# A feed-forward matrix computed by seven block products in place of eight (Strassen's form)

**Trace summary.** How to read it: one execution, slowest core, us unless ns; L and a number is a source line. 1 busy time by engine, 2 the same in 40 slices (tenths; PEclk the granted TensorE clock), 3 DMA queues, 4 the chain that set the end, 5 groups by cost and what they waited for, 6 DMA issues and landing times.

```text
span 1020.5 us, 21085 instructions
## 1 busy us (share of the span) xinstructions
PE 996.2 (98%) x8342; PEld 973.0 (95%) x8342; DVE 604.6 (59%) x904; ACT 418.5 (41%) x698; POOL 155.4 (15%) x228
## 2 busy tenths in 40 slices
PE   7799999999999999999999999999999999999998
PEld 7799999999999999989989999999999999999998
DVE  5366879988977979889735545644422234442221
ACT  5112234644643554464823544445421124542221
POOL 6300010331241141036200222200000000000110
PEclk9989999999999999999999999999999999999999
DMA  7923586688589488556655223544443434444442
GB/s 204 108 83 102 170 273 231 218 251 282 174 238 327 129 244 305 171 143 187 181 171 178 82 86 103 166 144 135 133 146 125 152 124 140 138 134 145 145 144 73
DMA packets 174127, 170.53 MB, mean 167 GB/s; under 512 B 8660, under 2 KB 163620, under 8 KB 171349
## 3 DMA queue, kind: packets, MB, share of 16 engines
q1 hardware_dynamic: 163016, 137.50, 42.4%
q0 software_dynamic: 11040, 32.05, 12.8%
HBM read 160.17 MB, written 64.86 MB: 220 GB/s over the span
## 4 chain that ended last, share of the span: by engine, by line
PE 78%; DVE 9%; DMA 6%; ACT 4%; issue 2%; SPq 0%; ACTq 0%; DVEq 0%
PE ps L702 71%; DMA w_raw<-in_w_in_dram 6%; DVE w_low L1350 3%; DVE conv L1243 2%; ACT w_high L1047 2%; PE ps L642 2%; PE ps L629 1%; PE ps L616 1%; PE ps L591 1%; PE ps L620 1%; DMA x_tok<-in_x_prompt_dram 1%; PE ps L598 1%; PE ps L831 1%; DVE xn_tok L1375 1%; DVE k L1267 0%
## 5 line engine op out<-in xcount | busy, mean ns | idle before, releaser
L1350 DVE TENSOR_TENSOR w_low<-w_raw,w_high 128x1024 fp32r<-128x1024 f32 x152 | 194.5, 1281 | 326.9 <-ACT w_high L1047 326.8
L1047 ACT ACTIVATE w_high<-w_raw 128x1024 fp32r<-128x1024 f32 x152 | 160.9, 1058 | 454.8 <-PE ps L702 398.7
L702 PE MATMUL ps<-x_high,w_high 128*128 128x260 f32 x1600 | 331.8, 287 | 10.3 <-DVE w_low L1350 8.5
L702 PE MATMUL ps<-x_high,w_low 128*128 128x260 f32 x1600 | 325.7, 284 | 0.0
L702 PE MATMUL ps<-x_low,w_high 128*128 128x260 f32 x1600 | 325.2, 283 | 0.0
L702 PEld LDWEIGHTS ps<-x_high,w_high 128*128 128x128 f32 x1600 | 248.5, 189 | 15.6 <-DVE w_low L1350 7.8
L702 PEld LDWEIGHTS ps<-x_high,w_low 128*128 128x128 f32 x1600 | 248.5, 189 | 0.0
L702 PEld LDWEIGHTS ps<-x_low,w_high 128*128 128x128 f32 x1600 | 248.2, 189 | 0.0
L1243 DVE SCALAR_TENSOR_TENSOR conv<-u_in,chan,conv 128x512 f32<-128x512 f32 x240 | 163.4, 744 | 0.2
L702 PE MATMUL ps<-hid_high,w_high 128*128 128x260 f32 x512 | 103.6, 284 | 0.0
L702 PE MATMUL ps<-hid_high,w_low 128*128 128x260 f32 x512 | 103.1, 283 | 0.0
(11 more groups left out here) (246 smaller groups left out, 1060.8 us busy)
## 6 DMA issues: line engine op xcount, KB each, us to landing
w_raw<-in_w_in_dram SPq DMA_DIRECT2D x68, 512.0 KB, 5.0
w_raw<-in_w_ff_dram SPq DMA_DIRECT2D x64, 512.0 KB, 4.0
out_dram<-in_cache_v_dram SPq DMA_DIRECT2D x64, 256.0 KB, 6.3
out_dram<-in_cache_k_dram SPq DMA_DIRECT2D x64, 256.0 KB, 4.0
out_dram<-in_cache_k_dram SPq DMA_DIRECT2D x8, 1022.0 KB, 6.9
out_dram<-in_cache_v_dram SPq DMA_DIRECT2D x8, 1022.0 KB, 11.1
k<-in_cache_k_dram POOLq DMA_DIRECT2D x8, 512.0 KB, 9.3
q<-new_qkv POOLq DMA_DIRECT2D x8, 512.0 KB, 8.8
```

The source lines that it names most:

```text
L702: mm = pe.matmul(out[:, h, :], w[:, k, n0:n0 + P], x[:, k0 + k, h * HT:(h + 1) * HT], start=(first and k == 0 and n == 0), stop=(last and ...
L1047: act.activation(w_high[a % 2][:, :, :], w_raw[a % 2][:, :, :], ACT.Copy).then_inc(cast_done, 1)
L1350: dve.tensor_tensor(w_low[a % 2][:, :, :], w_raw[a % 2][:, :, :], w_high[a % 2][:, :, :].bitcast(F32), ALU.subtract).then_inc(split_done, 1)
```

**Old kernel.**

- time, three runs: 1020.69, 1024.75, 1025.66 us (median 1024.75)
- the profiled execution: 1022.29 us, span 1020.5 us, granted TensorE clock 0.995
- TensorE busy: 996.2 us (98%), 8,342 matmuls
- weight loads of TensorE busy: 973.0 us (95%)
- VectorE busy: 604.6 us (59%)
- ScalarE busy: 418.5 us (41%)
- GpSimd busy: 155.4 us (15%)
- the chain that ended last: TensorE 78%, VectorE 9%, DMA 6%, ScalarE 4%

**Reference program.**

```python
def mixer_outputs(x, attn_outs, attn_lses, u_ext, gates, ...):
    ...
    merged = jax.nn.sigmoid(g_a) * a + jax.nn.sigmoid(g_c) * c
    h = x + merged @ w_o                                   # 1024 -> 1024
    hn = rmsnorm(h, norm2_g)
    return h + jnp.square(jax.nn.relu(hn @ w_ff1)) @ w_ff2 # 1024 -> 4096 -> 1024

# the convolution of the sampled tokens also reads 30 state rows for each:
u_ext = jnp.concatenate([state_conv[l], u], axis=1)        # state_conv (8, 30, 1024)
```

**Patch.** A job is a block of 1,024 hidden by 256 output channels of the second matrix; there are 16, two ("parts") to each group of two output tiles. A job's weights are cut 2 x 2: even and odd slices of the contraction against the two output tiles; its activations are cut 2 x 2 too, even and odd hidden tiles against the two halves of the rows. Seven operands of 4 slices each are formed from either side, by VectorE. Of the weight operands three are the raw blocks, four are sums; each is cast and split in a ring of four half-size slots. Seven PSUM banks hold the seven products, summed over the two parts; a group's eleven combinations into h_feat are spread over the first products of the next group, or follow each product at once in a chunk's last group. Job weights come in transfers of 1 MB into two buffers. The results are stored by SyncE instead of GpSimd. The state rows are loaded two samples at a time, each pair behind a further gated tile. Some small steps change places with it: the transposes of the state sums and a softmax scale.

```diff
 
+
+OPERAND = (0, 2, 4, 1, 3, 5, 6)
+BANK = (4, 5, 6, 0, 1, 2, 3)
+LATER = {5: (("h11 + P1", 0), ("h11 + P2", 1)), 6: (("U2", 2), ("U4", 3)), 7: (("h22 + P5", 3), ("h12 + P3", 4)),
+         9: (("U3", 5),), 11: (("h21 + P4", 6),), 12: (("h12 + U4", 4), ("h21 + U3", 6)), 13: (("h22 + U3", 5),)}
+AT_ONCE = ((("h11 + P1", 0),), (("h11 + P2", 1),), (("U2", 2),), (("U4", 3), ("h22 + P5", 3)),
+           (("h12 + P3", 4), ("h12 + U4", 4)), (("U3", 5), ("h21 + U3", 5), ("h22 + U3", 5)), (("h21 + P4", 6),))
+SUM_AT = {2: 3, 3: 1, 4: 4, 5: 2}
...
+
+        def slot(tiles, q):
+
+            return tiles[q % 4 // 2][:, q % 2 * 4:q % 2 * 4 + 4, :]
+
+        def block_of(job, row, col):
+
+            return jobs[job % 2][:, :, :].rearrange("p (k o) n -> p o k n", o=2)[:, col, :, row * P:(row + 1) * P]
+
+        def source(job, i):
+
+            return (block_of(job, 0, 0), block_of(job, 0, 1), block_of(job, 0, 0), s_first[:, :, :],
+                    block_of(job, 0, 1), block_of(job, 1, 0), block_of(job, 1, 1))[i]
 
...
 # SyncE
+            def load_job(job):
+
+                if job > 1:
+                    sp.wait_ge(lo_done, 7 * (job - 1))
+                c, m, part = job // 8, job % 8 // 2, job % 2
+                sp.dma_start(jobs[job % 2][:, :, :], wf2[2 * c + part][:, :, 2 * m * P:2 * (m + 1) * P]).then_inc(job_in[job % 2], 16)
...
+                for job in range(2, 8):
+                    load_job(8 * c + job)
+                    for i in range(3 if job < 6 else 2):
+                        at = (3 * (job - 2) + i if job < 6 else 12 + 2 * (job - 6) + i)
+                        copy_rows(2, 0, 4 * c + 2 + at // 8, at % 8, 8)
+                    if c and job in (5, 7):
+                        store_y((job - 5) // 2)
+            store_y(2)
+            store_y(3)
+
             sp.wait_ge(copies, 16 * (4 * (8 + 16) + 2 * (16 + 16)))
             sp.wait_ge(new_rows, 16 * 7)
...
 # TensorE
+            def product(c, m, part, i):
+
+                q = 14 * m + 7 * part + i
+                group = 4 * c + m
+                pe.wait_ge(lo_done, 56 * c + q + 1)
+                if part == 0:
+                    if group:
+                        pe.wait_ge(bank_read[i], group)
+                    if i == 0 and group:
+                        pe.wait_ge(p1_copied, group)
+                    if m == 0 and i in (3, 5):
+                        pe.wait_ge(tile_free, 32 + 16 * c + (14 if i == 3 else 15) + 1 + 2)
+                wh, wl = slot(w_high, q), slot(w_low, q)
+                for p in range(4):
+                    if m == 0 and i == 0:
+                        pe.wait_ge(hid_lo, 3 * (8 * c + 4 * part + p + 1))
+                    x = 4 * part + p
+                    for n, (w, o) in enumerate(((wh, hid_high), (wh, hid_low), (wl, hid_high))):
+                        mm = pe.matmul(ps[:, BANK[i], 0:HT], w[:, p, :], o[:, x, OPERAND[i], :],
+                                       start=(part == 0 and p == 0 and n == 0), stop=(part == 1 and p == 3 and n == 2))
+                mm.then_inc(prod_done, 1)
...
+                            mm = pe.matmul(ps[:, 4 + h, 0:HT], ones[:, :], h_ss[:, h * HT:(h + 1) * HT], start=True, stop=True)
+                        mm.then_inc(hss_done, 1)
+                for m in range(4):
+                    for part in range(2):
+                        for i in range(7):
+                            product(c, m, part, i)
+                            if c and m and part == 1 and i in (0, 2, 4):
+                                if i == 0:
+                                    pe.wait_ge(h22_done, 4 + m)
+                                r = 3 * (m - 1) + i // 2
+                                if r:
+                                    pe.wait_ge(y_free, r)
+                                if i == 4:
+                                    ys_transposes(m - 1, 7)
+                                else:
+                                    y_transposes(2 * (m - 1) + i // 2)
+                            if c and m == 3 and part == 1 and i == 5:
+                                pe.wait_ge(h12_done, 8)
+                                pe.wait_ge(y_free, 9)
+                                y_transposes(6)
+            pe.wait_ge(bank_read[6], 8)
+            pe.wait_ge(y_free, 10)
+            y_transposes(7)
+            ys_transposes(3, 4)
...
 # ScalarE
+            def cast_operand(c, q):
+
+                job, i = 8 * c + q // 7, q % 7
+                if q >= 4:
+                    act.wait_ge(prod_done, 56 * c + q - 4 + 1)
+                else:
+                    done(U_FF + 16 * c + 14 + q // 2, 0, 0)
+                if i in SUM_AT:
+                    act.wait_ge(s_done, 4 * job + SUM_AT[i])
+                else:
+                    act.wait_ge(job_in[job % 2], 16 * (job // 2 + 1))
+                act.activation(slot(w_high, q), source(job, i), ACT.Copy).then_inc(hi_done, 1)
...
+                        gp = 8 * c + j // 2
+                        high_odd(gp)
+                        high_even(gp)
+                        if j == 15:
+                            cast_operand(c, 4)
+                        high_sums(gp)
+                for q in range(5, 60):
+                    s, m = q - 4, (q - 4) // 14
+                    if q < 56:
+                        cast_operand(c, q)
+                    elif c == 0:
+                        cast_half(q - 56)
+                    if s % 14 == 7:
+                        group = 4 * c + m
+                        act.wait_ge(prod_done, 56 * c + s + 1)
+                        if group:
+                            act.wait_ge(bank_read[2], group)
+                        act.activation(p1_copy[:, :], ps[:, BANK[0], 0:HT], ACT.Copy).then_inc(p1_copied, 1)
+                    if c and m and s % 14 in (7, 9, 11):
+                        y_copy(3 * (m - 1) + (s % 14 - 7) // 2)
+            for r in (9, 10, 11):
...
 # VectorE
+            def scale(c, j):
+
+                dve.wait_ge(rsq_done, 16 * c + j + 1)
+                dve.tensor_tensor(hidb[:, j % 2, :], hidb[:, j % 2, :], h_rs2[:, :], ALU.mult).then_inc(hid_done, 1)
+
+            b11, b12, b21, b22 = hidb[:, 0, 0:HT], hidb[:, 0, HT:T], hidb[:, 1, 0:HT], hidb[:, 1, HT:T]
+
+            def t_first(gp):
+
+                dve.wait_ge(hid_done, 2 * gp + 2 + 2)
+                dve.tensor_tensor(t_sum[:, 1, :], b22, b12, ALU.subtract).then_inc(t_done, 1)
+                dve.tensor_tensor(b12, b12, b11, ALU.subtract).then_inc(t_done, 1)
+
+            def t_last(gp):
+
+                dve.wait_ge(t_done, 4 * gp + 2)
+                dve.tensor_tensor(t_sum[:, 0, :], b22, b12, ALU.subtract).then_inc(t_done, 1)
+                dve.wait_ge(t_done, 4 * gp + 3)
+                dve.tensor_tensor(t_sum[:, 2, :], b21, t_sum[:, 0, :], ALU.subtract).then_inc(t_done, 1)
+
+            def low_odd(gp):
+
+                dve.wait_ge(hid_hi, 3 * gp + 1)
+                dve.tensor_tensor(hid_low[:, gp % 8, 2:4, :], halves(hidb[:, 1, :]), hid_high[:, gp % 8, 2:4, :].bitcast(F32), ALU.subtract).then_inc(hid_lo, 1)
+
+            def low_even(gp):
+
+                dve.wait_ge(hid_hi, 3 * gp + 2)
+                dve.tensor_tensor(hid_low[:, gp % 8, 0:2, :], halves(hidb[:, 0, :]), hid_high[:, gp % 8, 0:2, :].bitcast(F32), ALU.subtract).then_inc(hid_lo, 1)
+
+            def low_sums(gp):
+
+                dve.wait_ge(hid_hi, 3 * gp + 3)
+                dve.tensor_tensor(hid_low[:, gp % 8, 4:7, :], t_sum[:, :, :], hid_high[:, gp % 8, 4:7, :].bitcast(F32), ALU.subtract).then_inc(hid_lo, 1)
+
+            def low_operand(c, q):
+
+                job, i = 8 * c + q // 7, q % 7
+                dve.wait_ge(hi_done, 56 * c + q + 1)
+                dve.tensor_tensor(slot(w_low, q), source(job, i), slot(w_high, q).bitcast(F32), ALU.subtract).then_inc(lo_done, 1)
+
+            def weight_sum(job, n):
+
+                a11, a12, a21, a22 = (block_of(job, r, o) for r in range(2) for o in range(2))
+                if n == 1:
+                    dve.wait_ge(job_in[job % 2], 16 * (job // 2 + 1))
+                    if job:
+                        dve.wait_ge(lo_done, 7 * (job - 1) + 4)
+                    dve.tensor_tensor(s_first[:, :, :], a21, a22, ALU.add).then_inc(s_done, 1)
+                elif n == 2:
+                    dve.wait_ge(s_done, 4 * job + 1)
+                    dve.tensor_tensor(a21, a11, a21, ALU.subtract).then_inc(s_done, 1)
+                elif n == 3:
+                    dve.wait_ge(s_done, 4 * job + 2)
+                    dve.wait_ge(lo_done, 7 * job + 1)
+                    dve.tensor_tensor(a11, s_first[:, :, :], a11, ALU.subtract).then_inc(s_done, 1)
+                else:
+                    dve.wait_ge(s_done, 4 * job + 3)
+                    dve.wait_ge(lo_done, 7 * job + 2)
+                    dve.tensor_tensor(a12, a12, a11, ALU.subtract).then_inc(s_done, 1)
+
...
+            def combine(c, m, op):
+
+                group = 4 * c + m
```

(205 more changed lines are left out.)

188 lines of the change are left out of this document (93 added, 95 removed).

**Predicted.** The prediction took TensorE to be the limit in the feed-forward stages. It summed 1024.75 - 23.1 (matmuls) - 4 (pacing) + 8 (VectorE waits) = 1005.7 us, leaned down to 1003 us, range 994 to 1014.

**Outcome.** The edit saved 3.1% of the run time.

The changed kernel takes 992.47 us (median of four runs, 989.90 to 995.89) where the kernel before takes 1024.95 us: a ratio of 0.9694, 95% interval 0.9653 to 0.9734. In the profiled executions the span fell from 1020.5 to 989.9 us, by 30.6 us.

The account below looks back on a forecast made before the run.

Parts of the forecast that it names:

- seven products for eight: Second feed-forward matrix: 192 of 1,536 matmuls removed where TensorE sets the end, worth 23.1 us.
- the charge for VectorE: Feed-forward part: small stalls from added VectorE work, 6 us at two passages and about 2 us elsewhere.
- The passage: First to second matrix: operand sums of the last pair stand between the first residues, 3 us of waiting each.
- The load: VectorE work per job pair: at most 19.9 us, just fitting the 20.2 us the pair lasts on TensorE.
- The strongest way to the other side: Eight job pairs: VectorE's ordered queue takes 25 us each, losing 38 us, about 1036 us; slower by over 0.5%: 0.07.
- The pacing: Early weight loads: state-row transfers taken off them, 4 us gained of TensorE's 6.8 us wait.
- paced rows on later loads: Later weight loads: paced state rows still share the DMA engines with them, limiting the gain to 4 us.
- back-to-back VectorE work and the lower profiled time before: Whole kernel: two reasons to lean the sum down from 1005.7 to 1003 us.

**Why the prediction was too slow.**

**The main cause was foreseen: seven products for eight where TensorE sets the end.** 192 matmuls of 120.1 ns left out are 23.1 us. The feed-forward part became 21.4 us shorter in the trace (374.96 to 353.59 us), and the kernel with everything of the change but the block products took 1012.0 us against 992.5 us with them. About two thirds of the gain of 32.5 us is this.

**The step that failed is the charge for VectorE: 8 us forecast, 1.7 us paid.** The prediction put 3 us of waiting at each passage from the first matrix to the second and 2 us elsewhere. TensorE's recorded wait for the last hidden residues was 0.7 us at the two passages together; counted by the starts of its matmuls it fell back by about 1.0 us at each. Elsewhere it lost nothing, and the end of the kernel became 0.3 us shorter.

- The passage was not summed up. After the last unit of the first matrix, VectorE's queue runs until 737.46 us, 11.6 us after TensorE ended that unit at 725.89 us. But the first job's seven products read only the first four pairs of hidden tiles, which were ready long before, and the second job's first product needs the last pair only in its fourth slice. That is 93 matmuls, 93 x 0.12 = 11.2 us of work that doesn't wait for the queue, and a wait of 0.3 us is left. The estimate asked what stands between the first residues, and not which operand TensorE needs when.
- The load was set too high. The prediction took the durations of single records, 0.69 us for 512 columns and 0.43 us for 260, and reached 19.9 us for a job pair of 20.2 us. Neighbours without a wait start 0.60 and 0.34 us apart, which makes 22 x 0.60 + 11 x 0.34 = 16.9 us, 84%; with the instructions that wait for the one before, VectorE was 86% busy in the second product stretch. The Trainium skill, "VectorE: DVE Perf Modes", section on the TRN2 errata, gives (N + 151)/0.96 ns for a float32 sum of two tensors, 691 ns for 512 columns; the records agree (group means of 684 to 692 ns), and the spacing of the starts shows that in an unbroken queue part of that is hidden.
- The strongest way to the other side, VectorE taking 25 us for a pair because each sum waits for the one before, did not come: other instructions stand between the sums, and TensorE was idle for 0.33 us of the first product stretch of 81.5 us.

The room is real but narrow. With 50 extra VectorE sums (17 us) among the products the feed-forward part took 6.7 us longer, mostly because TensorE waited for one product's bank (997.3 us for the whole kernel); with 50 extra reciprocals of about a microsecond the kernel took 1037.4 us, 44.9 us more. The mean load of 84% says little about either: what counts is how far the queue may lag at each place where TensorE needs something of it. At that bank, in the changed kernel, VectorE is done 0.2 us ahead of TensorE.

**The pacing was right in kind and too low in size.** The prediction gave 4 us to loading the state rows two samples at a time instead of all at once. Taken back in the changed kernel it cost 5.2 us; added to the old kernel with the two small moves it gained 8.1 us, with some 3 us of uncertainty. In the kernel before, the fifth unit's load shared the DMA engines with the state and filter rows and landed after 15.2 us, TensorE stood for 6.8 us, and the granted clock over the six microseconds behind the wait was 0.51, the lower level of 1.2 GHz: 384 matmuls took 48.97 us. In the changed kernel they took 46.35 us, with no wait ahead of them. So the wait has a second price of 2.6 us, which the prediction left out; it also feared the paced rows on later loads, and no such wait appeared (TensorE's other waits for weights over 15 to 125 us are 2.0 us in all, 1.7 us before). The Trainium skill, "TensorE: Matmul & The Clock Gate", Part 1, says that an array that has been idle is clocked at half rate until it has been busy for a while; the trace agrees (0.51), and with the pacing taken back and 50 transposes put into the wait the granted clock stayed at 1.00 and the 384 matmuls went from 47.83 to 46.39 us. The total time of that run did not show the gain.

**Two small moves were left out of the sum.** The old kernel with a softmax scale ahead of three VectorE residues and the transposes of the state sums one unit later took 0.9968 of its time (0.9953 to 0.9984), 3.3 us less. TensorE's wait for the scaled probabilities fell from 2.1 to 0.3 us. Whether the rest is the moves' work is open: in the profiled run the early wait for weights, far ahead of both moves, was shorter too, 4.6 us for 6.8 us. With the state rows at once it came out at 6.8, 6.0 and 4.6 us in three kernels.

Put together by the ratios, 19.9 us of block products, 8.1 us of pacing and 3.3 us of moves make 31.3 us, where 15, 4 and 0 were forecast. The prediction took 2.7 us more off, for back-to-back VectorE work and the lower profiled time before, without a sum. With VectorE's charge alone put right, its sum of 1005.7 us would be 999.4 us, still inside the range of 994 to 1014; the pacing and the moves took the time below it.

**What to carry to other kernels.**

When a matmul-bound stage trades matmuls for vector work, sum up the vector engine's queue by the spacing of neighbouring starts, and then walk through the places where the matmul engine needs a given operand or a free bank: what matters is the margin left there, not the mean load. At a passage between two stages, look up which operands the first matmuls read; if they are old ones, the late work hides behind them. Price a wait of the matmul engine with the slow matmuls behind it, and price every hunk of a diff, the small moves too.

**What was not expected of the hardware.**

Neighbouring VectorE instructions overlap in their records: 0.69 us long and 0.60 us apart for 512 columns, 0.42 and 0.34 us for 260. A reciprocal of 128x156 lasted 1.12 us, with the next start 1.03 us later.

Waits of TensorE at nearly the same place left stretches of different length at the lower clock behind them. After the wait of 6.8 us in the kernel before, which ended at 52.05 us, the granted clock is 0.50 until 57 us (28 matmuls from 52 to 58 us); after the wait of 6.0 us with the pacing taken back, which ended at 51.16 us, it is 0.50 until 54 us (43 matmuls from 52 to 58 us, against 53 with no wait). The 384 matmuls behind the waits took 48.97 and 47.83 us, against 46.35 us without one. What sets the length was not tested.
